# Scores of past key chunks as pairs of 64-row products, with the forgetting factor moved out of the product

## The edit

- The chunks of queries are taken in the order 4 3 5 6 2 7 1 0; all places that address a chunk follow the list GS.
- Keys of earlier chunks ("far") no longer use the six extra rows. The first 512 keys of a chunk lie on partitions 0 to 63 and the other 512 on partitions 64 to 127, Q lies on both halves, and the two score products of a slot take one half each (64 rows). Keys of the queries' own chunk ("near") keep the 70 rows.
- The forgetting of far keys becomes two factors: exp(start - F[j]) is multiplied into V (a new VectorE operation on 128x8x65 for each of 224 far chunks, "v"), and exp(F[t] - start) into the sum of far products (VectorE, "hf" or "hb"). Far and near keys of a head are two accumulations that VectorE adds. The factors of a chunk are made by "eg" (VectorE) and "ee" (one exponential on ScalarE). The first stage stores F and the chunk starts for this.
- K's load is two transfers per chunk in place of one, Q's three in place of one; K and V buffers are 4 in place of 6, buffers of probabilities 3 in place of 4.
- RATE_5 goes from 0.22 to 0.24, RATE_B from 0.42 to 0.65.

```diff
+GS = (4, 3, 5, 6, 2, 7, 1, 0)
-RATE_5, RATE_B = 0.22, 0.42
+RATE_5, RATE_B = 0.24, 0.65
...
 def attn_tiles():
+        for h in range(0, 8, 2):
+            for hh, far in ((h, True), (h, False), (h + 1, False), (h + 1, True)):
+                if far:
+                    for c in range(g):
+                        chunks.append((o, hh, c, True))
+                        for j in range(4):
+                            tiles.append((o, hh, [(8 * c + j, 0, 4, 0, False)], len(chunks) - 1))
+                            tiles.append((o, hh, [(8 * c + 4 + j, 0, 4, 0, False)], len(chunks) - 1))
+                else:
+                    chunks.append((o, hh, g, False))
+                    tiles += [(o, hh, n, len(chunks) - 1) for n in near]
...
 def plan():
+    for (o, h, far, _), end in zip(W.segs, W.seg_last):
+        dve.append((end // 2 + 1, 0, seg_key(o, h, far)))
+    for n in W.far:
+        dve.append((max(W.chunk_first[n] // 2 - 2, 0), -1, ("v", n)))
...
 def stage2(K):
-    NKV = 6
+    NKV = 4
-        Kc = [sb(f"a_K{i}", [KR, 1024], BF16) for i in range(NKV)]
+        Kc = [sb(f"a_K{i}", [128, 1024], BF16) for i in range(NKV)]
+        Vs = [sb(f"a_Vs{i}", [128, 8, 65], BF16) for i in range(2)]
-        pT = [sb(f"a_pT{i}", [128, 1024], BF16) for i in range(4)]
+        pT = [sb(f"a_pT{i}", [128, 1024], BF16) for i in range(3)]
...
# scores(a)
+                    if far:
+                        r, k0 = half * 64, (pieces[0][0] - 8 * c - 4 * half) * 128
+                        mm = pe.matmul(S[a % 2][:, half * 512:half * 512 + 512], lhsT=k_t[r:r + 64, k0:k0 + 128], rhs=q_t[r:r + 64, 512:1024],
+                                       start=True, stop=True)
+                        continue
...
# outputs(a)
+                    if i_t == chunk_first[ci]:
+                        if far:
+                            pe.wait_ge(s_dve, dn["v", ci])
+                    v_t = Vs[far_n[ci] % 2] if far else Vc[ci % NKV]
+                    new = i_t == W.seg_first[sg]
+                    if new:
+                        prior = [p for p in range(sg) if W.seg_bank[p] == W.seg_bank[sg]]
+                        if prior:
+                            pe.wait_ge(s_dve, dn[seg_key(*W.segs[prior[-1]][:3])])
...
# VectorE
+                elif kind == "hf":
+                    dve.wait_ge(s_act, an["ee", o])
+                    v.inc(dve.tensor_tensor(out=fS[:], in0=o_bank(o, h, True), in1=far_factor(o, h), op=ALU.mult))
...
+            def weigh(n):
+                dve.wait_ge(s_act, an["ee", o])
+                dve.wait_ge(s_vv[n % NKV], 16 * (n // NKV + 1))
+                if k >= 2:
+                    dve.wait_ge(s_pv, chunk_last[W.far[k - 2]] + 1)
+                e8 = et[o % 2][:, 32 + 64 * c + 8 * h:40 + 64 * c + 8 * h]
+                v.inc(dve.tensor_tensor(out=Vs[k % 2][:], in0=Vc[n % NKV][:], in1=e8.unsqueeze(2).to_broadcast([128, 8, 65]), op=ALU.mult))
```

More of the change, by code:

```diff
@@ L250, in front @@
         G = sb("p_G", [128, 8, 2, 4])
+        start = Tt[:].rearrange("p h o t -> p (h o t)")[:, 0:8]
         g1 = sb("p_g1", [64, 128])
@@ L423, in event @@
                     sp.wait_ge(s_R, ch + 1)
+                    sp.dma_start(out=K.G_d[ch, :, 0:64], in_=G[:].rearrange("p h o t -> p (h o t)")).then_inc(s_gst, 16)
+                    sp.dma_start(out=K.G_d[ch, :, 64:72], in_=start).then_inc(s_gst, 16)
                     for h in range(8):
@@ L987, in side @@
                         dve.wait_ge(s_rst[ch % 2], 256 * (ch // 2))
+                    dve.tensor_copy(out=start, in_=EX[ch % 2][:, :, 0])
                     dve.tensor_copy(out=g1[:], in_=pgt).then_inc(s_g1, 1)
@@ L1097, in attn_tiles @@
 def attn_tiles():
-    tiles = []
+    tiles, chunks = [], []
     for o in range(NCH):
[L1102 to L1111, removed]
@@ L1119, in plan, with seg_key, done_key @@
+    return tiles, chunks
+DVE_OPS = {"h": 2, "hf": 1, "ha": 3, "hn": 1, "hb": 4, "v": 1, "eg": 2, "T": 1, "t1": 1, "t2": 1, "x": 4, "arg": 4, "yo": 1, "za": 2, "zb": 3, "ua": 1, "ub": 2, "o": 1, "fin": 1, "sq": 1}
+def seg_key(o, h, far):
+    if GS[o] == 0:
+        return ("h", o, h)
+    return ("hf" if far else "ha", o, h) if h % 2 == 0 else ("hb" if far else "hn", o, h)
+def done_key(o, h):
+    return ("h" if GS[o] == 0 else "ha" if h % 2 == 0 else "hb", o, h)
 def plan():
     W = Ctx()
-    tiles = attn_tiles()
@@ L1124, in plan @@
-    W.tiles = tiles
+    tiles, chunks = attn_tiles()
+    W.tiles, W.chunks = tiles, chunks
     W.NSLOT = len(tiles) // 2
-    W.first = [next(i for i, t in enumerate(tiles) if t[0] * 8 + t[1] == u) for u in range(64)]
-    W.last = [W.first[u + 1] - 1 if u + 1 < 64 else len(tiles) - 1 for u in range(64)]
+    W.chunk_first = [next(i for i, t in enumerate(tiles) if t[3] == n) for n in range(len(chunks))]
+    W.chunk_last = [W.chunk_first[n + 1] - 1 if n + 1 < len(chunks) else len(tiles) - 1 for n in range(len(chunks))]
@@ new lines, in plan @@
+    W.segs, W.seg_of = [], {}
+    for n, (o, h, c, far) in enumerate(chunks):
+        if not W.segs or W.segs[-1][:3] != (o, h, far):
+            W.segs.append((o, h, far, n))
+        W.seg_of[n] = len(W.segs) - 1
+    W.seg_first = [W.chunk_first[sg[3]] for sg in W.segs]
+    W.seg_last = [W.seg_first[i + 1] - 1 if i + 1 < len(W.segs) else len(tiles) - 1 for i in range(len(W.segs))]
+    W.seg_bank = [(h % 2 if GS[o] == 0 else (0 if far == (h % 2 == 0) else 1)) for o, h, far, _ in W.segs]
@@ L1128, in plan @@
+    W.last = [max(i for i, t in enumerate(tiles) if t[0] * 8 + t[1] == u) for u in range(64)]
+    W.first_of = [next(i for i, t in enumerate(tiles) if t[0] == o) for o in range(NCH)]
+    W.far = [n for n, ch in enumerate(chunks) if ch[3]]
     order = []
@@ L1145, in plan @@
     dve, act = [], []
-    for u in range(64):
-        dve.append((W.last[u] // 2 + 1, 0, ("h", u // 8, u % 8)))
-    turned = [(W.last[8 * g + 7] // 2 + 3, [("T", g, 0), ("T", g, 1)]) for g in range(NCH)]
+    for (o, h, far, _), end in zip(W.segs, W.seg_last):
+        dve.append((end // 2 + 1, 0, seg_key(o, h, far)))
+    for n in W.far:
+        dve.append((max(W.chunk_first[n] // 2 - 2, 0), -1, ("v", n)))
+    for o in range(NCH):
+        if GS[o] > 0:
+            at = max(W.first_of[o] // 2 - 24, W.last[8 * (o - 2) + 7] // 2 + 6 if o >= 2 else 0, 0)
+            dve.append((at, -2, ("eg", o)))
+            act.append((at + (4 if o else 0), -1, ("ee", o)))
+    turned = [(W.last[8 * g + 7] // 2 + 4, [("T", g, 0), ("T", g, 1)]) for g in range(NCH)]
     due = {}
@@ L1275, in stage2 @@
     W = plan()
-    tiles, NSLOT, first, last = W.tiles, W.NSLOT, W.first, W.last
-    NKV = 6
+    tiles, chunks, NSLOT, last = W.tiles, W.chunks, W.NSLOT, W.last
+    NKV = 4
     with ExitStack() as st:
@@ L1329, in stage2 @@
         banks = [PD[0][:], PD[1][:], S[0][:, 0:512], S[0][:, 512:1024], S[1][:, 0:512], S[1][:, 512:1024], O[0][:], O[1][:]]
-        s_kv = [K.sem(f"a_kv{i}") for i in range(NKV)]
+        s_gt = K.sem("a_G")
+        s_kk = [K.sem(f"a_k{i}") for i in range(NKV)]
+        s_vv = [K.sem(f"a_v{i}") for i in range(NKV)]
         s_q = [K.sem(f"a_q{i}") for i in range(3)]
@@ L1357, in stage2 @@
         pf, an, d1, dn = W.pf, W.an, W.d1, W.dn
[L1360 to L1366, removed]
@@ L1368, in sp_prog @@
-        def sp_prog():
-            for i, (g, h, c) in enumerate(chunks):
-                u = g * 8 + h
-                if c == 0:
+        far_n = {n: k for k, n in enumerate(W.far)}
+        chunk_first, chunk_last = W.chunk_first, W.chunk_last
+        turned_at = {next(i for i, ch in enumerate(chunks) if ch[0] == o and chunk_first[i] >= W.first_of[o] + (25 if GS[o] == 0 else 48)) for o in range(1, NCH)}
+        def sp_prog():
+            sp.dma_start(out=Gt[:], in_=K.G_d.rearrange("c p n -> p c n")).then_inc(s_gt, 16)
+            q_in = set()
+            for i, (o, h, c, far) in enumerate(chunks):
+                u = o * 8 + h
+                if u not in q_in:
+                    q_in.add(u)
@@ L1372, in sp_prog @@
                     if u >= 3:
                         sp.wait_ge(s_pv, last[u - 3] + 1)
-                    sp.dma_start(out=Qb[u % 3][:], in_=K.Q_d[h, :, (NCH - 1 - g) * 512:(NCH - g) * 512]).then_inc(s_q[u % 3], 16)
+                    own = slice(GS[o] * 512, (GS[o] + 1) * 512)
+                    sp.dma_start(out=Qb[u % 3][0:KR, 0:512], in_=K.Q_d[h, :, own]).then_inc(s_q[u % 3], 16)
+                    for r in range(2):
+                        sp.dma_start(out=Qb[u % 3][64 * r:64 * r + 64, 512:1024], in_=K.Q_d[h, 0:64, own]).then_inc(s_q[u % 3], 16)
@@ L1512, in scores @@
                         k0 = (kt - 8 * c) * 128
-                        mm = pe.matmul(S[a % 2][:, c0:c0 + nq * 128], lhsT=k_t[:, k0:k0 + 128],
-                                       rhs=q_t[:, i0 * 128:(i0 + nq) * 128], start=(j == 0), stop=(not masked and j == len(pieces) - 1))
```

(57 more changed lines are left out.)

77 lines of the change are left out of this document (49 added, 28 removed).

## The program it belongs to

```
h = rmsnorm(x, g_norm) * (1 + scale) + shift
q, k, v, f_logit, z_a, u, z_b, g_a, g_b = split(h @ w_in)      # 8 heads of 64
F = cumsum(log_sigmoid(f_logit + b_f), axis=time)              # one number per token and head
s[t, j] = q[t].k[j] / 8 + F[t] - F[j],   j <= t only
y_a = softmax(s) @ v * silu(z_a)
y_b = s5_ssm(u, ...)             # complex diagonal state space; then gelu, a glu, silu(z_b)
merged = sigmoid(g_a) * (y_a @ w_up_a) + sigmoid(g_b) * (y_b @ w_up_b)
out = rmsnorm(x + gate * (merged @ w_out), g_final)
```

## The kernel as it stood

| | |
|---|---|
| median time, 2 runs | 2109.19 us (2108.19 to 2110.19) |
| profiled execution's own time | 2106.55 us |
| span of the slowest core in the profile | 2104.8 us (all cores 2092.8 to 2104.8) |
| TensorE busy in the span | 1933.8 us (92%) |
| ScalarE busy in the span | 1500.1 us (71%) |
| VectorE busy in the span | 1040.8 us (49%) |
| mean granted TensorE clock, per core | 0.978 to 0.982 |
| 1000 to 1700 us: TensorE, ScalarE, VectorE busy | 688.15, 665.40, 185.85 us |
| 1780 to 2100 us: TensorE, ScalarE, VectorE busy | 304.54, 92.19, 174.77 us |
| first exponential of stage 2 | between 620 and 630 us |

### One profiled run, no edit

One profiled execution on the slowest core, in us unless ns is written; L12 is line 12 of the kernel. 1 busy time (PEld: TensorE's weight loads), 2 busy tenths in 40 slices (PEclk: granted clock), 3 DMA queues, 4 the chain that ended last, 5 costly groups with the idle time before them and its releaser, 6 DMA issues.

```text
span 2104.8 us, 50279 instructions; the slowest of 8 cores (2092.8 to 2104.8 us)
## 1 busy us (share of the span) xinstructions
PE 1933.8 (92%) x17221; PEld 1064.5 (51%) x17458; DVE 1040.8 (49%) x1873; ACT 1500.1 (71%) x1930; POOL 384.8 (18%) x478
## 2 busy tenths in 40 slices
PE   6799988898869999999999999999999999999997
PEld 1455544443435555555555555555555566444443
DVE  5476777767736666666311332233124223564564
ACT  2355445465649999999999999999999998222232
POOL 2232432423212333232100010001000100101111
PEclk9899999999979999999999999999999999999999
DMA  9957678435485888775533242425423632312320
GB/s 251 217 139 204 197 197 258 166 128 183 116 255 165 207 199 212 190 214 150 138 78 93 74 137 73 129 73 143 136 74 88 195 88 77 130 61 61 121 80 40
DMA packets 157971, 301.92 MB, mean 143 GB/s; under 512 B 24744, under 2 KB 90696, under 8 KB 154504
## 3 DMA queue, kind: packets, MB, share of 16 engines
q0 software_dynamic: 52512, 156.43, 26.4%
q1 hardware_dynamic: 104352, 140.12, 23.5%
q10 hardware_dynamic: 864, 2.15, 0.4%
HBM read 227.12 MB, written 85.20 MB: 148 GB/s over the span
## 4 chain that ended last, share of the span: by engine, by line
PE 57%; ACT 6%; issue 4%; DVE 3%; DMA 0%; POOL 0%; DVEq 0%; SPq 0%; ACTq 0%; POOLq 0%
PE a_S L1513 21%; PE a_O L1536 11%; PE z_pf L1636 9%; ACT a_pT L1697 5%; PE z_pf L1622 3%; PE z_pf L1607 3%; PE a_S L1636 2%; PE a_S L1607 2%; PE a_S L1622 1%; PE a_O L1636 1%; PE z_pf L1566 1%; PE a_O L1607 1%; PE a_O L1622 1%; PE a_S L1517 1%; DVE z_x L1830 1%
## 5 line engine op out<-in xcount | busy, mean ns | idle before, releaser
L1697 ACT ACTIVATE a_pT<-a_S 128x1024 bf16<-128x1024 f32 x1056 | 1047.1, 1027 | 56.4 <-PE a_O L1536 21.2
L1513 PE MATMUL a_S<-a_Q,a_K 70*128 70x512 bf16 (+3 forms) x2304 | 643.4, 364 | 49.4 <-ACT a_pT L1697 25.9
L1536 PEld LDWEIGHTS a_O<-a_V,a_pT 128*128 128x128 bf16 x8448 | 395.9, 98 | 224.2 <-issue 10.6
L1536 PE MATMUL a_O<-a_V,a_pT 128*128 128x65 bf16 x8448 | 433.3, 194 | 0.0
L1513 PEld LDWEIGHTS a_S<-a_Q,a_K 70*128 70x128 bf16 x2304 | 196.3, 97 | 265.5 <-issue 130.8
L660 PE MATMUL p_pf<-p_hT,wu 128*128 128x512 bf16 x497 | 126.1, 408 | 31.5 <-DVE p_Q L819 13.8
L1802 DVE SCALAR_TENSOR_TENSOR z_t<-z_th,z_pf 128x512 f32<-128x512 bf16 x77 | 52.9, 687 | 205.8 <-PE z_pf L1622 169.4
L483 POOL TENSOR_SCALAR p_hn<-p_x,p_rstd 128x1024 bf16<-128x1024 f32 x32 | 103.0, 3218 | 199.8 <-DVE p_rstd L835 199.4
L634 PE MATMUL p_pf<-wv,p_hT 128*128 128x512 bf16 x492 | 119.1, 382 | 5.7 <-DVE p_V L818 2.4
L1441 POOL TENSOR_SCALAR z_rstd<-z_ss 128x4 f32<-128x4 f32 (+1 forms) x11 | 2.1, 191 | 640.5 <-ACT z_junk L1669 345.4
L660 PE MATMUL p_pf<-p_hT,wk 128*128 128x512 bf16 x496 | 117.2, 386 | 0.8
(11 more groups left out here) (333 smaller groups left out, 2892.7 us busy)
## 6 DMA issues: line engine op xcount, KB each, us to landing
a_K<-K_d SPq DMA_DIRECT2D x288, 140.0 KB
a_V<-V_d SPq DMA_DIRECT2D x288, 130.0 KB
p_x<-x POOLq DMA_DIRECT2D x56, 512.0 KB, 6.5
z_x<-x POOLq DMA_DIRECT2D x32, 512.0 KB, 7.2
out<-z_x POOLq DMA_DIRECT2D x32, 512.0 KB, 4.8
M_d<-s_M SPq DMA_DIRECT2D x32, 320.0 KB, 4.7
z_mg<-M_d POOLq DMA_DIRECT2D x32, 320.0 KB, 3.8
V_d<-p_V POOLq DMA_DIRECT2D x16, 520.0 KB, 7.7
```

The lines of the kernel that those rows point to most:

```text
L1513: mm = pe.matmul(S[a % 2][:, c0:c0 + nq * 128], lhsT=k_t[:, k0:k0 + 128], rhs=q_t[:, i0 * 128:(i0 + nq) * 128], start=(j == 0), stop=(not ...
L1536: mm = pe.matmul(o3[:, i0 + t, :], lhsT=pT[a % 4][:, c0:c0 + 128], rhs=v_t[:, kt - 8 * c, :], start=new, stop=ends)
L1697: act.activation(out=pT[a % 4][:], in_=S[a % 2][:], func=AF.Exp).then_inc(s_exp, 1)
```

## Expected

The prediction took TensorE to bound slots after the state space, and ScalarE at 1.15 us once changed. From 2109 us it took 100 for the shorter end and added 20 for VectorE, waits and buffers: about 2030 us, range 1985 to 2125.

## Measured

The kernel now needs 5.5% more time.

| | before | after |
|---|---|---|
| median time, 2 runs each | 2109.19 us (2108.19 to 2110.19) | 2225.64 us (2217.62 to 2233.67) |
| ratio after to before, 95% interval | | 1.0552 (1.0387 to 1.0717) |
| profiled execution's own time | 2106.55 us | 2217.62 us |
| span of its slowest core | 2104.8 us | 2216.5 us |
| mean granted TensorE clock, per core | 0.978 to 0.982 | 0.955 to 0.965 |

The change makes the kernel 5.5% slower.

What follows compares the result with a forecast made beforehand.

Steps and rivals of the forecast that it cites:

- After the state space, TensorE sets the length of a slot, 1.11 us: Slots after the state space, before the change: scores 0.44 us, products with V 0.24, 0.43 left for two dense matmuls.
- Two products on different row halves run side by side: Score products of far keys: the assumed overlap on TensorE, from which the saving of 0.22 us a slot follows.
- 896 of 1056 slots lose 0.22 us of TensorE: Slots with far keys: each pair frees 0.22 us of TensorE, which the rate of 0.65 fills with dense matmuls.
- The prediction's own rival: TensorE empties itself twice a slot, up to 0.16 us each: 90 us added, about 2200 us; chance of slower 0.18.
- ScalarE becomes the bound at 1.15 us a slot, and the slots together stay near 1,155 us: Slots with dense: tanh adds 0.15 us to ScalarE's exponential of 1.0, against TensorE's 1.10; slots without dense fall to 1.0.
- The end gets 100 us shorter, 1.1 chunks of dense work at 90 us each: Stretch from 1780 to 2105 us: 5.5 of eight chunks done before the last slot, against 4.4, saves 100 us.
- 20 us for VectorE, bank waits and buffers: Added cost of 224 products on VectorE (155 us of work), tighter waits for two output banks and smaller buffers: 20 us.

## Afterwards

### Why the prediction was wrong

The forecast was 2030 us (range 1985 to 2125), and the kernel took 2225.64 us, ratio 1.0552 (1.0387 to 1.0717).

The main cause of the missing gain: two score products on the two row halves do run side by side, but a 64-row product between 128-row ones costs TensorE 0.10 us at each change, two changes a slot, and that uses up the 0.22 us that the pair saves. With two serial 70-row products put in place of each pair, and all else as changed, the kernel took 1.0646 of before (1.0614 to 1.0679), hardly more than with the pairs, and a slot with far keys and three dense matmuls took 1.32 us with pairs and 1.32 us without. With 64-row products on the same half, so that nothing ran side by side but the changes stayed, the slot took 1.53 us, 0.21 longer than with 70-row products.

With no gain to pay for it, the rest of the change made the kernel 116 us slower. The higher rates are the largest part: with the old rates back, and all else as changed, it took 1.0283 (1.0250 to 1.0316), 57 us less. The product of V with its forgetting factor is the second: with the old rates and without it the kernel took 1.0132 (1.0068 to 1.0196), another 32 us less. The last 28 us are open.

Point by point:

- *After the state space, TensorE sets the length of a slot, 1.11 us.* Right for the kernel before; and it still sets it after the change, at 1.32 us with three dense matmuls.
- *Two products on different row halves run side by side.* Right: 0.39 us for both, where one 128-row product by itself shows 0.38. The Trainium skill, "TensorE: Matmul & The Clock Gate", Part 3 on packing, has matmuls of different row groups overlap almost wholly, and the trace agrees.
- *896 of 1056 slots lose 0.22 us of TensorE.* This is the step that failed. The net is at most 0.02 us in a slot that TensorE bounds: 0.22 us saved, 0.20 us lost at the two changes of height, and a slot of 1.32 us with the pair and without it. With two dense matmuls and a pair it took 1.11 us, as before the change. The prediction's own rival named the place: TensorE has to empty itself at each change of product height. It priced a change at up to 0.16 us and the total at about 2200 us; measured are 0.10 us and 2226 us. That the two totals are close is luck: at 0.10 us a change the rival's own sum, 896 x (0.20 - 0.22), gives no loss at all, and the measured loss has other parts. What the traces show at a change is that the weight load no longer runs ahead: it starts together with its matmul, where between 70-row and 128-row products it starts 0.21 us before it. How the 0.10 us divides between emptying TensorE and this load is not shown. The Trainium skill, "TensorEngine Tiling (Array Packing)", Tiling Modes, says that changing the tiling mode drains TensorE. The trace agrees that each change costs time, 0.10 us.
- *ScalarE becomes the bound at 1.15 us a slot, and the slots together stay near 1,155 us.* Wrong, as a consequence: the slots on core 2 went from 1163.7 to 1378.2 us. Only the slots without dense are ScalarE's, as forecast; they last 0.96 us in the kernel before with the new rates, and TensorE idles in them.
- *The end gets 100 us shorter, 1.1 chunks of dense work at 90 us each.* The sum is right, 321.1 to 218.7 us, but by luck: by the plan 4.2 chunks were left at the end before and 2.8 after, so 1.4 chunks moved, and each takes 77 us (321.1 us over 4.2 chunks). And with no TensorE time freed, this was work moved, not saved. The higher rate then lost time: it leaves slots without dense (120 in the kernel before with the new rates, about 34 us), and makes TensorE wait for the evictions of its two banks (15.5 us against 3.2). That kernel, with nothing changed but the rates, took 2161.59 and 2163.53 us against about 2108.
- *20 us for VectorE, bank waits and buffers.* Too small: this is the second term that was mis-sized. With the old rates 60 us remain, 44 of them in the 358 slots of the state space, where VectorE was already busy for 239 of 374 us. The average over the middle, where VectorE was a quarter busy, was the wrong place to read. Leaving out the product of V with its factor brought the ratio from 1.0283 to 1.0132, so that product and its early wait for V's load cost some 32 us. Smaller rings of buffers alone, in the kernel before, cost nothing that shows (2113.49 and 2113.86 us against 2108.24 to 2115.29, and one run of 2129.82).

What stays open are the last 28 us or so. Some 18 us of them lie in the state space's slots (392.7 us against 374.4 on core 2). The two accumulations per head and their extra VectorE operations, the loads of K and Q in smaller pieces and the new order of the chunks were not run alone.

### What to carry to other kernels

Count a pair of half-height matmuls together with what stands around it: here each change between 64-row and 128-row products cost 0.10 us, so one pair of 512 columns between full-height work gained nothing. More pairs in a row should pay for the two changes: an estimate from 0.22 us saved by each pair and 0.20 us for the two changes, not run. A plan that deals out side work should get a higher rate only after the trace shows that the engine has been freed; moved work shortens the end and lengthens the rest by as much, plus the idle slots it leaves behind. Price new work for a secondary engine in the stretch where that engine is fullest, not by its average.

### What the runs showed of the hardware

- The change of product height: 0.10 us from 128 to 64 rows and 0.10 us back at full clock. It is the same whether the 64-row products run side by side (0.32 us from scores to the next product, against 0.22 for one matmul of 512 columns) or one after the other (0.53 against 0.43 us for 70 rows).
- The weight loads around it: between 70-row and 128-row products the load starts 0.21 us ahead of its matmul (1300.74 and 1300.95 us in the kernel before); at a change to 64 rows it starts together with its matmul (both at 1301.23 us in the kernel after).
- 70 rows behave as full height: between them and 128-row matmuls there is no gap (0.22 us from the last dense matmul to the scores, in the kernel after with serial 70-row products).
- An idle stretch of TensorE can cost twice: after a wait of 2.43 us for VectorE at 1237.16 us the pair at 1239.41 us took 0.60 us, against 0.39 us at full clock; the granted clock of 1238 to 1242 us was 0.58, mostly the lower level (1.2 GHz). Over the state space's slots the mean granted clock fell from 0.97 to 0.91 with the change, and to 0.73 in the run with 64-row products on one half.
